# A fused two-block transformer kernel: latent unit loaded second, forget gate's second half in seven products, second value unit split over two levels

**Profile.** The page is one execution under the profiler, slowest core; times in us unless marked ns, Lnnn a source line. Parts: engine busy times, 40 slices in busy tenths (PEclk is TensorE's granted clock), DMA queues, the critical chain, the costliest instruction groups (busy, mean ns, idle before and its releaser), DMA issues.

```text
span 1570.5 us, 21027 instructions
## 1 busy us (share of the span) xinstructions
PE 1257.4 (80%) x9222; PEld 818.6 (52%) x9222; DVE 562.7 (36%) x997; ACT 208.0 (13%) x426; POOL 2.8 (0%) x7
## 2 busy tenths in 40 slices
PE   9999999998666766665665665665666999999998
PEld 8989979974323312211221221221221588999986
DVE  5777467951001010010010010010010497798534
ACT  2003232020000000000000000000000211135401
POOL 0000000000000000000000000000000000000000
PEclk9999999999978977777777777787788999999999
DMA  9343274689999999999999999999999654434340
GB/s 374 143 162 139 85 264 170 271 362 433 443 428 433 437 431 433 434 434 436 434 432 434 436 434 432 434 437 434 431 431 430 275 214 161 161 109 170 112 153 36
DMA packets 20568, 506.61 MB, mean 323 GB/s; under 512 B 4240, under 2 KB 4368, under 8 KB 6544
## 3 DMA queue, kind: packets, MB, share of 16 engines
q1 hardware_dynamic: 20208, 505.28, 77.1%
q10 hardware_dynamic: 288, 0.26, 0.0%
HBM read 504.48 MB, written 1.05 MB: 322 GB/s over the span
## 4 chain that ended last, share of the span: by engine, by line
PE 54%; DMA 40%; DVE 4%; issue 1%; ACT 0%; SPq 0%; DVEq 0%; ACTq 0%
DMA ring<-in_experts 37%; PE psP L1400 13%; PE psP L779 10%; PE psP L1398 9%; PE psP L1347 8%; PE psP L827 4%; PE psA L842 2%; DMA arena<-in_experts 2%; DVE arena L2071 2%; PE psP L1440 2%; PE psB L1762 1%; PE psB L1333 1%; DVE ring L2071 1%; PE psA L758 1%; DMA X<-in_x 1%
## 5 line engine op out<-in xcount | busy, mean ns | idle before, releaser
L2071 DVE TENSOR_TENSOR X<-X,psA 128x512 f32<-128x512 f32 x66 | 45.2, 687 | 696.7 <-PE psA L842 682.5
L779 PE MATMUL psP<-ring,arena 128*32 128x512 f32 x1024 | 147.9, 730 | 127.8 <-DMA ring<-in_experts 127.8
L779 PE MATMUL psP<-arena 128*32 128x512 f32 x1024 | 145.3, 718 | 125.6 <-DMA arena<-in_experts 125.4
L779 PEld LDWEIGHTS psP<-ring,arena 128*32 128x32 f32 x1024 | 37.8, 131 | 234.4 <-issue 229.5
L779 PEld LDWEIGHTS psP<-arena 128*32 128x32 f32 x1024 | 35.0, 129 | 230.7 <-DMA arena<-in_experts 118.6
L1400 PE MATMUL psP<-arena,ring 128*128 128x128 f32 x992 | 116.9, 276 | 1.8 <-DVE score L2071 1.8
L1400 PEld LDWEIGHTS psP<-arena,ring 128*128 128x128 f32 x992 | 113.7, 192 | 3.0 <-issue 2.7
L827 PE MATMUL psP<-arena 128*32 128x512 f32 x512 | 73.8, 741 | 22.4 <-DMA arena<-in_experts 21.0
L827 PE MATMUL psP<-ring,arena 128*32 128x512 f32 x512 | 72.8, 726 | 23.3 <-DMA ring<-in_experts 21.9
L1400 PE MATMUL psP<-spare,ring 128*128 128x128 f32 x640 | 74.7, 275 | 0.0
L2071 DVE TENSOR_TENSOR ring<-ring 128x1024 f32<-128x1024 f32 x61 | 73.7, 1220 | 1.1 <-DMA ring<-in_u_dq 0.5
(11 more groups left out here) (354 smaller groups left out, 1429.7 us busy)
## 6 DMA issues: line engine op xcount, KB each, us to landing
arena<-in_experts SPq DMA_DIRECT2D x7, 4096.0 KB, 22.3
ring<-in_experts SPq DMA_DIRECT2D x7, 4096.0 KB, 23.3
ring<-in_u_gl SPq DMA_DIRECT2D x6, 2048.0 KB, 8.4
ring<-in_u_hq SPq DMA_DIRECT2D x2, 2048.0 KB, 22.6
ring<-in_u_hv SPq DMA_DIRECT2D x2, 2048.0 KB, 12.0
ring<-in_u_hg SPq DMA_DIRECT2D x2, 2048.0 KB, 8.6
ring<-in_u_ga SPq DMA_DIRECT2D x2, 2048.0 KB, 8.6
ring<-in_u_gb SPq DMA_DIRECT2D x2, 2048.0 KB, 9.0
```

Of the source, the lines that this page charges most:

```text
L779: mm = pe.matmul(z[j * CAP:(j + 1) * CAP, :], x[:, 4 * half + k, j * CAP:(j + 1) * CAP], held[c % 4][:, k // 2, j, (k % 2) * 512:(k % 2 + ...
L2071: return dve.tensor_tensor(o, a, b, op)
```

**Timings so far.**

- time, median of 3 runs: 1574.53 us (1574.34 to 1576.32)
- profiled execution: time, span: 1572.25 us, 1570.5 us
- TensorE matmul busy: 1257.4 us (80% of the span)
- VectorE busy: 562.7 us (36%)
- ScalarE busy: 208.0 us (13%)
- chain that ended last, by engine: PE 54%, DMA 40%, DVE 4%, issue 1%
- first 280 us: TensorE busy, VectorE busy: 277.22 us, 184.43 us
- first 280 us: waits of TensorE with a named releaser: 3, of 1.1, 1.1 and 0.2 us
- granted TensorE clock, first 280 us: 1.00 in each stretch

**Task.**

```python
h = rmsnorm(x, attn_norm_w[l])
z = h @ w_in[l]
hq, hf, hi, hg, cq, ckv, kr, gate_a, gate_b = jnp.split(z, split_idx, axis=-1)
o_a = hgrn2_mixer(hq, hf, hi, hg, lb_all[l], hg_out_norm_w[l])
...
def hgrn2_mixer(q_raw, f_raw, i_raw, g_raw, lb, out_norm_w):
    q = jax.nn.silu(q_raw) * (HG_KDIM ** -0.5)
    fg = lb + (1.0 - lb) * jax.nn.sigmoid(f_raw)
    k = 1.0 - fg
    bcum = jnp.cumsum(jnp.log(fg), axis=2)
    attn[t, s] = sum(q[t] * k[s] * exp(bcum[t] - bcum[s]))   # for s <= t
```

**Modification.** The 192-column unit `ch` becomes the second in the ring and the second that TensorE works on, in place of `hf1`. `hf1` joins `FAST`, so it is computed third, with seven products, its sums and its merge; the trigonometry that VectorE did under "hf1" now follows that merge. All units from `hf1` to `cl` lie one ring slot further, and `hq1`'s load waits for `hf0`. Between levels 0 and 1 only the first 12 of the 28 matmuls of `hv1` are left, the other 16 lie between levels 1 and 2, and `cl` between 2 and 3.

```diff
 def units_1():
-    u = [(f"hf{i}", "w_in", 1024 + 512 * i, 512, 8) for i in range(2)]
+    u = [("hf0", "w_in", 1024, 512, 8), ("ch", "w_in", 4608, 192, 8), ("hf1", "w_in", 1536, 512, 8)]
...
-    u += [("cl", "w_in", 4096, 512, 8), ("ch", "w_in", 4608, 192, 8)]
+    u += [("cl", "w_in", 4096, 512, 8)]
...
-FIRST = ["hq0", "hq1", "hv0", "hv1", "cl", ...
+FIRST = ["hf1", "hq0", "hq1", "hv0", "hv1", "cl", ...
...
-GATED = ("hq", "hg", "ga", "gb", "dg", "mg", "xg", "gl")
+GATED = ("hf", "hq", "hg", "ga", "gb", "dg", "mg", "xg", "gl")
...
-    proj("hf0", "hf1")
+    proj("hf0", "ch")
     p.append(("halves", "x", ""))
+    sums("hf1")
     sums("hq0")
+    late("hf1")
+    proj("hf1")
     sums("hq1")
     late("hq0")
     proj("hq0")
...
-    fill = ["hv1", "cl", "ch", "hg0", "hg1", "ga0", "ga1", "gb0"]
+    fill = [None, "hv1", "cl", "hg0", "hg1", "ga0", "ga1", "gb0"]
     for n in range(1, len(LEVELS) + 2):
...
+        if not fill[n - 1]:
+            p.append(("head", ("hv1", 12), ""))
+            p.append(("level", n, level_region(n)))
+            continue
         if fill[n - 1] in before:
             sums(before[fill[n - 1]])
         if fill[n - 1] in FIRST and fill[n - 1] != "ga0":
             late(fill[n - 1])
         proj(fill[n - 1])
-        if fill[n - 1] == "ch":
-            p.append(("head", ("hg0", 4), ""))
         p.append(("level", n, level_region(n)))
...
# TensorE
-                    if arg == "hf1":
+                    if arg == "ch":
                         pe.wait_ge(hT_half, 1)
                         w = unit_ap(arg)
...
-                        proj(key, arg, lambda o, k: w[:, k, o * P:o * P + P], columns_of, KC, feats_out)
+                        proj(key, arg, tokens_of, lambda o, k: w[:, k], KC, rows_out(192))
...
# ScalarE
-                    if arg[:2] in ("hq", "hg", "ga", "gb"):
+                    if arg[:2] in ("hf", "hq", "hg", "ga", "gb"):
                         act.wait_ge(merged, MERGED[arg])
                         out_ = rows_of(arg) if arg in BY_TOKENS else feats_of(arg)
-                        act.activation(out_, out_, ACT.Silu if arg[0] == "h" else ACT.Sigmoid).then_inc(empty[r], 1)
+                        act.activation(out_, out_, ACT.Silu if arg[:2] in ("hq", "hg") else ACT.Sigmoid).then_inc(empty[r], 1)
...
# VectorE
                 elif name == "proj" and arg == "hf1":
+                    merge(arg, key)
                     dve.wait_ge(pos_in, 16)
```

More of the change, by code:

```diff
@@ L133 @@
 SLOTS_2 = 3
-FIRST = ["hq0", "hq1", "hv0", "hv1", "cl", "hg0", "hg1", "ga0", "ga1", "gb0", "gb1", "wa0", "wa1", "wb0", "wb1", "wo0", "wo1"]
+FIRST = ["hf1", "hq0", "hq1", "hv0", "hv1", "cl", "hg0", "hg1", "ga0", "ga1", "gb0", "gb1", "wa0", "wa1", "wb0", "wb1", "wo0", "wo1"]
 OUT = ("wo0", "wo1", "w20")
@@ L710, in feats_of @@
         def feats_of(arg):
-            if arg[:2] in ("hq", "ga", "gb"):
+            if arg[:2] in ("hf", "hq", "ga", "gb"):
                 i = int(arg[2])
-                return {"hq": hq, "ga": GA, "gb": GB}[arg[:2]][:, 4 * i:4 * i + 4, :]
+                return {"hf": pre, "hq": hq, "ga": GA, "gb": GB}[arg[:2]][:, 4 * i:4 * i + 4, :]
             if arg[:2] == "wa":
@@ L1549, in _, with tokens_of @@
                             mm.then_inc(full[r], 1)
-                    if arg == "hf1":
+                    if arg == "ch":
                         pe.wait_ge(hT_half, 1)
                         w = unit_ap(arg)
-                        def columns_of(o, k):
+                        def tokens_of(o, k):
                             if o == 0 and k == KC // 2:
                                 wait_empty(pe, ("root_row", "x"))
-                            return hT[:, k, :]
-                        proj(key, arg, lambda o, k: w[:, k, o * P:o * P + P], columns_of, KC, feats_out)
+                            return hT[:, k, o * P:(o + 1) * P]
+                        proj(key, arg, tokens_of, lambda o, k: w[:, k], KC, rows_out(192))
                     if arg in ("hq0", "hq1", "ga0", "ga1", "gb0", "gb1"):
@@ L1564, in _ @@
                         token_major(key, arg, hT)
-                    elif arg == "ch":
-                        token_major(key, arg, hT, cols=192)
                     elif arg in ("uq0n", "uq1n"):
@@ L1891, in _ @@
                 elif name == "proj":
[L1892 to L1898, removed]
+                    if arg == "hf0":
+                        wait_empty(act, key)
+                        act.activation(pre[:, 0:4, :], pre[:, 0:4, :], ACT.Sigmoid).then_inc(hf0_sig, 1)
                     elif arg in ("hq0", "hq1"):
```

**After the run.** New time over old: 1.0018, so close to no change.

The changed kernel takes 1576.04 us (median of 17 runs, 1574.24 to 1579.32); the kernel before 1574.3 us (17 runs). The ratio is 1.0018 with a 95% interval of 1.0011 to 1.0024, which is 2.8 us more, between 1.7 and 3.8; the two medians by themselves lie 1.7 us apart. A second comparison (10 and 13 runs) gave 1.0025 (1.0015 to 1.0034). The change makes the kernel slower by about 0.2%.

A forecast was written before the change was run, and what follows sets the result against it. TensorE was taken to bound the stage, busy for 277.2 of the first 280 us. From 1574.5 us, less 1.3 us saved in hf1, plus a 3.2 us wait at hv1, came 1576.4 us, range 1573.2 to 1578.8 us.

The forecast's parts named there:

- counter-case: VectorE reaches hv1's late sum without holding TensorE up, leaving only the saving: 1573.2 us; no chance of its own given.
- The saving: In the gate's second half, hf1, seven products in place of eight remove 1.3 us of TensorE time (13.81 against 12.50 us).
- The new wait: After level 1, TensorE needs hv1's late sum at +5.3 us, VectorE ends it at 8.45 us: TensorE waits 3.2 us.
- No other wait: hf1's sums are ready at 27.6 us, needed at 28.9 us; extra VectorE work fits and later units keep their spacing.
- reach the end nearly whole: TensorE's loss or gain in this stage reaches the end, because the expert loads filling the run's middle start behind it.
- The forecast's +1.9 us: Whole change against the kernel before: 1574.5 - 1.3 + 3.2 = 1576.4 us; within 0.2% had chance 0.77.

**Why the prediction was right.**

The prediction was 1576.4 us, from 1574.5 us, less 1.3 us for the seven products of `hf1`, plus 3.2 us for a new wait behind the split of `hv1`. Measured were 1576.04 us and a ratio of 1.0018 (1.0011 to 1.0024).

**The main cause of the slowdown** is the order of VectorE's work around the split. With only four of `hv1`'s seven products left after level 1, TensorE needs `hv1`'s late weight sum 5.3 us after the level, and VectorE makes it only after level 1's copy and multiplications and after three sums for `cl`. TensorE waits 3.15 us. Four other traces with the split and this order had 3.15 or 3.16 us there, and in one with the gap filled by unused products the late sum came just as late. With `cl`'s sums moved ahead of level 1, where VectorE was idle for 3.3 us, and nothing else changed, the wait was at most 0.25 us and the kernel took 0.9991 (0.9982 to 1.0000) of the time of the one before, in place of 1.0018. That is 1.4 us less than before, and the forecast's own counter-case, no wait and only the saving left, had 1.3 us less.

**The saving.** The forecast was 1.3 us for seven products in place of eight. The unit went from 13.81 to 12.51 us, and putting it back alone cost 1.30 us of TensorE's time in the trace. The small unit `ch` was also 0.20 us shorter (5.20 against 5.40 us), which was not forecast. That is not its early place: with the split alone, where `ch` comes late but right behind `cl`, it took 5.20 us too. In these traces a unit that begins behind a level takes some 0.2 us more than one that begins behind another unit (12.28 us against 12.09 us for a whole one).

**The new wait.** The forecast took it from the kernel before: there VectorE ended the same sequence 8.45 us after level 1, and TensorE would be ready after 5.3 us. After the change VectorE ended it 8.5 us after level 1 and TensorE was ready after 5.4 us. The difference of 3.2 us was met by 3.15 us. This worked because every operation in the sequence was already in the old trace with its duration, and only the moment at which TensorE asks for its end had moved.

**No other wait.** The forecast said that the sums of `hf1`, ready at 27.6 us, would come before TensorE asks for them at 28.9 us, and that the later units keep their spacing. The last of the three sums ended at 27.28 us, TensorE went on to the first product that needs them at 28.57 us without a gap, no later wait was new, and from `cl` on the units stand 13.51 us apart as before. The forecast also had the delay reach the end nearly whole: the stage was late by 3.64 us, the first expert load by 3.6 us and the span by 3.4 us.

**What the sum lacked.** It priced the idle time by its length alone. In a trace without a low clock the later units are 2.11 us late: 3.15 us of wait and 0.45 us that `hv1` took longer beside it (some 0.2 us of that is its second beginning behind a level), less 1.30 us for the seven products and 0.20 us for the small unit. The forecast's +1.9 us is so near partly by luck, since two terms that it left out, 0.45 us of cost and 0.20 us of gain, nearly cancel. In the trace of the first execution they are 3.64 us late, and 1.61 us of that is `hv1`'s last product, which ran at half the clock and took 3.60 in place of 1.99 us. The two traces stand for a sum of +2 us and +3.5 us, and the measured ratios stand for +2.8 us (1.7 to 3.8) and, in the second comparison, +3.9 us (2.4 to 5.3). The forecast's +1.9 us lies at the lower end of the first interval and under the second, so the slowdown was forecast somewhat too small. How many of the runs without a trace had a low clock isn't known, so how much of the measured median it makes is open. With the wait filled by unused products the ratio was 1.0013 (1.0003 to 1.0022), which is +2 us and fits a sum without it, but the intervals overlap.

**What to carry to other kernels.**

When a unit of work is cut in two to fill a gap, look not at the work but at what its second part needs and when: the deadlines of all inputs of that part come nearer by the length of the part moved away, while the engine that makes them keeps its order. The check takes two numbers from the trace before, the end of the helper's sequence after the cut and the work that is left to hide it. If the helper is idle ahead of the step that stands between the two parts, as VectorE here for 3.3 us ahead of level 1, move its work there: that turned a ratio of 1.0018 into one of 0.9991.

**What the runs showed of the hardware.**

The same idle time of 3.15 us on TensorE, after more than 70 us of nearly unbroken work, had different effects in different executions. In one the granted clock was 0.50 (1.2 GHz) right after it and for some three microseconds, and eight records took 3.60 us; in one it fell about a microsecond after TensorE had started again and was 0.50 from 89 to 92 us, the records took 2.82 us and the next 128 records 1.89 us in place of 1.30 us; in three it stayed at 1.00 (2.4 GHz), and they took 1.99 us. Waits of 1.1 us, at 149 us in the kernel before and 152 us after, were not followed by slower products. The Trainium skill's page "TensorE: Matmul & The Clock Gate", in its section "Part 1: The HAM clock gate (the "warmup" mystery)", says that the clock is gated by how busy the array has recently been and that the monitor runs freely, without starting anew with the kernel. That would leave room for the same wait to bring the clock down in one execution and not in another, and the five traces agree with it (two falls, three without); that it is this mechanism that chose between them no run here shows.

Two of eight traces had a pause of 0.67 and 1.07 us behind 118 of the 128 short matmul records of a level, to which the profile gives no releaser. In both a 16 KB packet of the queue of instruction loads had ended 1.4 us before TensorE went on (89.62 to 90.98 us and 84.10 to 85.51 us). One of the two kernels was traced twice; the second time the packet ended at 89.84 us, TensorE ran at the lower clock, came to that record 2.15 us later and did not pause. A load of instructions that comes too late for such short matmuls would explain all three, but that is argued from three traces and no run tests it.
